# Another order for the loads and matmuls of the prologue, and half of the query copies moved to GpSimd

### Which function is being tuned?

```python
def rmsnorm(x, g):
    y = x * lax.rsqrt(jnp.mean(x * x, axis=-1, keepdims=True) + 1e-6)
    return y * g

hn = rmsnorm(x, ln_mix_pre)
q, k, v = split(hn @ w_qkv, 3)                  # 16 heads of 64
z = einsum('bhqd,bhkd->bhqk', q, k) / 8         # strictly causal
log_stay = where(before, log_sigmoid(-z), 0)
log_pass = cumsum(log_stay, reverse) - log_stay
a = where(before, exp(log_sigmoid(z) + log_pass), 0)
x = x + rmsnorm((a @ v) @ w_o, ln_mix_post)
hn = rmsnorm(x, ln_ffn_pre)
x = x + rmsnorm((silu(hn @ w_g) * (hn @ w_u)) @ w_down, ln_ffn_post)
```

### Which lines change?

The unit list puts both value units ahead of the query units, and query unit 0 is used after five value slices. The mean squares are then taken after all values with query units 3 to 7 still to come. The value copies and their low parts move between the query splits and ahead of the split of key unit 0; all second halves of the keys come after the query transposes. ScalarE runs one small Sigmoid at the start. It copies each half head of the high queries once, and GpSimd makes the second copy from SBUF.

```diff
--- before.py
+++ after.py
@@ -51,7 +51,7 @@
 
 V_UNITS = KT // VKT
 GU_UNITS = KT * 2 * CHUNK // D
-UNITS = [("v", 0, 0), ("q", 0), ("q", 1), ("v", 0, 1)] + [("q", kt) for kt in range(2, KT)] + [("k", 0), ("k", 1)]
+UNITS = [("v", 0, u) for u in range(V_UNITS)] + [("q", kt) for kt in range(KT)] + [("k", 0), ("k", 1)]
 for _q in range(1, VQ):
     UNITS += [("k", 2 * _q)] + [("v", _q, u) for u in range(V_UNITS)] + [("k", 2 * _q + 1)]
 UNITS += [("o", p) for p in range(PAIRS)]
@@ -201,6 +201,7 @@
 
         x_pair = [sem(f"x_pair{i}") for i in range(KT // 2)]
         x_late = sem("x_late")
+        table_ready = sem("table_ready")
         v_first = sem("v_first")
         raw_in = [sem(f"raw_in{b}") for b in range(RING)]
         gain_in = sem("gain_in")
@@ -233,6 +234,7 @@
         qT_full = sem("qT_full")
         q_hi_done = sem("q_hi_done")
         q_lo_done = sem("q_lo_done")
+        q_copied = sem("q_copied")
         k_full = sem("k_full")
         k_scaled = sem("k_scaled")
         k_hi = sem("k_hi")
@@ -373,17 +375,12 @@
             sp.dma_start(raw[:, 0, v_cols(0)], units[0, :, v_cols(0)]).then_inc(v_first, 16)
             load_x(0, slice(NT // 2, NT), x_late)
             sp.dma_start(raw[:, 0, v_cols(1)], units[0, :, v_cols(1)]).then_inc(raw_in[0], 16)
-            load_unit(INDEX["q", 0])
-            load_unit(INDEX["q", 1])
             load_x(1, every, x_pair[1])
             load_unit(INDEX["v", 0, 1])
-            load_unit(INDEX["q", 2])
             load_x(2, every, x_pair[2])
-            load_unit(INDEX["q", 3])
-            load_unit(INDEX["q", 4])
+            load_unit(INDEX["q", 0])
             load_x(3, every, x_pair[3])
-            load_unit(INDEX["q", 5])
-            for n in range(INDEX["q", 6], INDEX["o", 6]):
+            for n in range(INDEX["q", 1], INDEX["o", 6]):
                 load_unit(n)
 
 
@@ -439,48 +436,58 @@
                 act.wait_ge(v_full, NT * q + t + 1)
                 if q:
                     act.wait_ge(av_done, QUARTER * q)
-                else:
-                    act.wait_ge(rstd_done, 1)
                 nc.scalar.activation(v_parts(t)[0], v_bank(q, t), ACT.Copy, scale=rstd[:, t:t + 1]).then_inc(v_hi, 1)
 
             act.dma_start(gain[:, :], g_mix_pre).then_inc(gain_in, 16)
 
 
+            act.wait_ge(consts, 2)
+            nc.scalar.activation(ss[:, 5:6], mhalf[:, 0:1], ACT.Sigmoid).then_inc(table_ready, 1)
             act.wait_ge(gain_in, 16)
             tokens_high(0)
             values_high(0)
             for i in range(1, 4):
                 tokens_high(i)
             values_high(1)
-            for kt in range(KT):
-                if kt == 2:
-                    values_high(2)
-                    values_high(3)
-                if 2 <= kt + 1 < KT:
-                    tokens_high(kt + 3)
+            square(0)
+            square(1)
+            tokens_high(4)
+            tokens_high(5)
+            values_high(2)
+            values_high(3)
+            square(2)
+            tokens_high(6)
+            tokens_high(7)
+            split_hi(INDEX["q", 0])
+            square(3)
+            tokens_high(8)
+            tokens_high(9)
+            split_hi(INDEX["q", 1])
+            split_hi(INDEX["q", 2])
+            for kt in range(4, KT):
+                square(kt)
+            for kt in range(3, 7):
                 split_hi(INDEX["q", kt])
-                square(kt)
+            act.wait_ge(rstd_done, 1)
+            v_high(0, 0)
+            v_high(0, 1)
+            split_hi(INDEX["q", 7])
+            for t in range(2, NT):
+                v_high(0, t)
             split_hi(INDEX["k", 0])
-
             act.wait_ge(q_part, KT)
-            act.wait_ge(rstd_done, 1)
             for c in range(2):
                 nc.scalar.activation(q_sb[:, cols(c)], OB[c][:, :], ACT.Copy, scale=rstd[:, 0:1]).then_inc(q_moved, 1)
-            for t in range(4):
-                v_high(0, t)
             for c in range(2):
                 act.wait_ge(rb_full, c + 1)
                 nc.scalar.activation(rstd_b[:, cols(c)], OB[c][:, :], ACT.Copy).then_inc(rb_done, 1)
-            for t in range(4, NT):
-                v_high(0, t)
 
             split_hi(INDEX["k", 1])
             for b in range(2):
                 act.wait_ge(qT_full, b + 1)
                 for h in range(2):
-                    for rows in (OTHER[h], OWN[h]):
-                        copy = nc.scalar.activation(q_hi2[rows, 4 * b:4 * b + 4, h, :], four(ZB[b][OWN[h], :]), ACT.Copy)
-                    copy.then_inc(q_hi_done, 1)
+                    nc.scalar.activation(q_hi2[OWN[h], 4 * b:4 * b + 4, h, :], four(ZB[b][OWN[h], :]),
+                                         ACT.Copy).then_inc(q_hi_done, 1)
 
             def k_high(p, c):
                 act.wait_ge(k_scaled, 2 * p + c + 1)
@@ -615,6 +622,12 @@
 
             pool.wait_ge(ms_done, 1)
             nc.gpsimd.tensor_tensor(rstd[:, 0:NT], ms[:, 0:NT], mhalf[:, :], ALU.pow).then_inc(rstd_done, 1)
+            for b in range(2):
+                for h in range(2):
+                    pool.wait_ge(q_hi_done, 2 * b + h + 1)
+                    nc.gpsimd.tensor_copy(q_hi2[OTHER[h], 4 * b:4 * b + 4, h, :],
+                                          q_hi2[OWN[h], 4 * b:4 * b + 4, h, :].bitcast(F32)).then_inc(q_copied, 1)
+
             pool.wait_ge(k_lo, 2 * PAIRS)
             pool.wait_ge(gains_in, 32)
             nc.gpsimd.tensor_tensor(gg[:, :], g_post[:, :], g_ffn[:, :], ALU.mult).then_inc(gg_ready, 1)
@@ -679,23 +692,38 @@
             for i in range(1, 4):
                 tokens_low(i)
             values_low(1)
-            for kt in range(KT):
-                if kt == 2:
-                    values_low(2)
-                    values_low(3)
-                if 2 <= kt + 1 < KT:
-                    tokens_low(kt + 3)
-                split_lo(INDEX["q", kt])
-                if kt:
-                    add_square(kt)
-            split_lo(INDEX["k", 0])
+            add_square(1)
+            tokens_low(4)
+            tokens_low(5)
+            values_low(2)
+            values_low(3)
+            add_square(2)
+            tokens_low(6)
+            tokens_low(7)
+            split_lo(INDEX["q", 0])
+            add_square(3)
+            tokens_low(8)
+            tokens_low(9)
+            split_lo(INDEX["q", 1])
+            split_lo(INDEX["q", 2])
+            for kt in range(4, KT):
+                add_square(kt)
+            split_lo(INDEX["q", 3])
+            split_lo(INDEX["q", 4])
             dve.wait_ge(ms_full, 1)
             nc.vector.tensor_scalar_add(ms[:, 0:NT], MSB[:, 0:NT], EPS).then_inc(ms_done, 1)
+            split_lo(INDEX["q", 5])
+            split_lo(INDEX["q", 6])
             dve.wait_ge(rstd_done, 1)
+            v_low(0, 0)
+            split_lo(INDEX["q", 7])
             for t in range(NT):
                 nc.vector.tensor_scalar(spread[:, t * P:(t + 1) * P], ident[:, :], 0.0, rstd[:, t:t + 1],
                                         ALU.mult, ALU.add).then_inc(spread_done, 1)
-            for t in range(4):
+            for t in range(1, 4):
+                v_low(0, t)
+            split_lo(INDEX["k", 0])
+            for t in range(4, NT):
                 v_low(0, t)
 
             for b in range(2):
@@ -755,8 +783,6 @@
             k_scale(0, 1)
             for c in range(2):
                 k_low(0, c)
-            for t in range(4, NT):
-                v_low(0, t)
             dve.wait_ge(consts, 6)
             dve.wait_ge(zeros, 2)
             for e in range(HEADS - 2):
@@ -958,12 +984,15 @@
             warm(WARM)
             for kt in range(KT):
                 first_values(kt)
-                q_unit(kt)
+                if kt >= 4 and kt < KT - 1:
+                    q_unit(kt - 4)
             pe.wait_ge(sq_added, KT - 1)
             for t in range(NT):
                 mm = nc.tensor.matmul(MSB[:, t:t + 1], sq_sum[:, t * P:(t + 1) * P], one[:, :], start=True, stop=True)
             mm.then_inc(ms_full, 1)
-            k_tiles(0, 0, range(0, 6))
+            for kt in range(3, KT):
+                q_unit(kt)
+            k_tiles(0, 0, range(0, 5))
             for c in range(2):
                 pe.wait_ge(spread_done, 4 * c + 4)
                 pe.wait_ge(q_moved, c + 1)
@@ -971,8 +1000,7 @@
                     t = 4 * c + i
                     mm = nc.tensor.transpose(OB[c][:, i * P:(i + 1) * P], spread[:, t * P:(t + 1) * P], ident[:, :])
                 mm.then_inc(rb_full, 1)
-            k_tiles(0, 0, range(6, KT))
-            k_tiles(0, 1, range(0, 2))
+            k_tiles(0, 0, range(5, KT))
             pe.wait_ge(v_lo, 4)
             for b in range(2):
                 pe.wait_ge(q_moved, b + 1)
@@ -980,7 +1008,7 @@
                     p = 4 * b + i
                     mm = nc.tensor.transpose(ZB[b][:, i * P:(i + 1) * P], q_sb[:, p * P:(p + 1) * P], ident[:, :])
                 mm.then_inc(qT_full, 1)
```

(3 more changed lines are left out.)

### What did one profiled run look like?

The page is one execution under the profiler, slowest core; times in us unless marked ns, Lnnn a source line. Parts: engine busy times, 40 slices in busy tenths (PEclk is TensorE's granted clock), DMA queues, the critical chain, the costliest instruction groups (busy, mean ns, idle before and its releaser), DMA issues.

```text
span 410.4 us, 5366 instructions; the slowest of 8 cores (403.7 to 410.4 us)
## 1 busy us (share of the span) xinstructions
PE 366.6 (89%) x2051; PEld 314.7 (77%) x2051; DVE 305.7 (75%) x433; ACT 221.4 (54%) x336; POOL 10.4 (3%) x17
## 2 busy tenths in 40 slices
PE   4799998987999897999989899977777899999994
PEld 2689987766999775999867899865555688888883
DVE  1599367999521999531799732699999999999984
ACT  3696288565212664221765211757547678876851
POOL 3000010000000000000000000001001000000000
PEclk9899999999899999799999899989989999999999
DMA  7996401121000131000121000076999999999901
GB/s 217 327 295 196 144 12 43 51 102 53 0 2 2 51 102 54 0 2 2 46 93 66 2 2 0 2 264 251 302 302 339 327 317 317 354 343 322 335 20 51
DMA packets 19609, 58.54 MB, mean 143 GB/s; under 512 B 1920, under 2 KB 6272, under 8 KB 19584
## 3 DMA queue, kind: packets, MB, share of 16 engines
q1 hardware_dynamic: 19296, 57.68, 42.5%
q10 hardware_dynamic: 288, 0.53, 0.6%
HBM read 57.68 MB, written 0.52 MB: 142 GB/s over the span
## 4 chain that ended last, share of the span: by engine, by line
PE 34%; DVE 31%; issue 24%; ACT 5%; DMA 3%; SPq 1%; POOL 0%; POOLq 0%; DVEq 0%; ACTq 0%
DVE stay L729 9%; PE bank L881 9%; PE bank L882 8%; PE bank L883 8%; DVE w_lo L629 5%; DVE AT L722 4%; DMA x_in<-in_xT 3%; DVE kk L715 3%; DVE A L734 3%; PE bank L1018 2%; DVE k_tmp L674 2%; ACT stay L494 1%; PE bank L920 1%; PE bank L919 1%; PE bank L918 1%
## 5 line engine op out<-in xcount | busy, mean ns | idle before, releaser
L881 PE MATMUL bank<-w_hi,hnT_hi 128*128 128x256 f32 (+1 forms) x208 | 63.1, 303 | 3.3 <-DVE w_lo L629 3.1
L882 PE MATMUL bank<-w_lo,hnT_hi 128*128 128x256 f32 (+1 forms) x208 | 62.4, 300 | 0.0
L883 PE MATMUL bank<-w_hi,hnT_lo 128*128 128x256 f32 (+1 forms) x208 | 62.2, 299 | 0.0
L881 PE MATMUL bank<-hnT_hi,w_hi 128*128 128x512 f32 x128 | 51.2, 400 | 1.2 <-DVE q_lo L709 1.2
L629 DVE TENSOR_TENSOR w_lo_f<-raw_f,w_hi 128x1024 fp32r<-128x1024 f32 x42 | 49.1, 1219 | 1.6 <-ACT w_hi L414 1.6
L883 PE MATMUL bank<-hnT_hi,w_lo 128*128 128x512 f32 x128 | 50.0, 391 | 0.0
L882 PE MATMUL bank<-hnT_lo,w_hi 128*128 128x512 f32 x128 | 49.9, 390 | 0.0
L729 DVE TENSOR_TENSOR_SCAN stay<-stay,diag_one 128x1024 f32<-128x1024 f32 x16 | 36.6, 2288 | 14.1 <-ACT A L496 13.9
L414 ACT ACTIVATE w_hi<-raw 128x1024 fp32r<-128x1024 f32 x42 | 43.6, 1059 | 6.1 <-PE bank L883 5.5
L666 DVE SCALAR_TENSOR_TENSOR V<-bank,rstd,V 128x128 fp32r<-128x128 f32 x64 | 18.7, 345 | 37.5 <-ACT V L444 37.4
L881 PEld LDWEIGHTS bank<-w_hi,hnT_hi 128*128 128x128 f32 x208 | 41.9, 202 | 4.2 <-DVE w_lo L629 3.9
(11 more groups left out here) (119 smaller groups left out, 736.3 us busy)
## 6 DMA issues: line engine op xcount, KB each, us to landing
raw<-in_units SPq DMA_DIRECT2D x43, 512.0 KB, 6.1
raw_f<-in_units SPq DMA_DIRECT2D x42, 512.0 KB, 12.0
raw_e<-in_units SPq DMA_DIRECT2D x12, 512.0 KB, 14.6
x_in<-in_xT SPq DMA_DIRECT2D x3, 1024.0 KB, 9.9
x_in<-in_xT SPq DMA_DIRECT2D x2, 512.0 KB, 5.8
raw<-in_units SPq DMA_DIRECT2D x2, 256.0 KB, 7.2
g_post<-in_mix_post SPq DMA_DIRECT2D x1, 512.0 KB, 7.0
g_ffn<-in_ffn_pre SPq DMA_DIRECT2D x1, 512.0 KB, 8.9
```

The source lines that it names most:

```text
L881: nc.tensor.matmul(dst, a_hi_, b_hi, start=start, stop=False)
L882: nc.tensor.matmul(dst, a_hi_, b_lo, start=False, stop=False)
L883: return nc.tensor.matmul(dst, a_lo_, b_hi, start=False, stop=stop)
```

### How fast was the old version?

| | |
|---|---|
| time, median of 3 runs | 411.21 us (410.95 to 412.34) |
| time of the profiled execution | 412.16 us |
| its span on the slowest core | 410.4 us (all cores: 403.7 to 410.4) |
| TensorE matmuls busy | 366.6 us, 89% |
| VectorE busy | 305.7 us, 75% |
| ScalarE busy | 221.4 us, 54% |
| GpSimd busy | 10.4 us, 3% |
| TensorE busy in 0-10, 10-20, 20-30, 30-40, 40-50, 50-60, 60-70 us | 4.72, 8.09, 8.66, 10.00, 10.00, 10.00, 8.85 us |
| granted clock in the same stretches | 0.96, 0.87, 1.00, 1.00, 1.00, 1.00, 1.00 |

### Faster or slower?

Change in run time: +0.75%.

The changed kernel takes 413.86 us (median of 20 runs, 411.85 to 439.31) against 411.31 us for the kernel before (median of 20, 409.34 to 435.96). The ratio is 1.0075, with a 95% interval of 1.0055 to 1.0095: about 3.1 us slower. The widest times of both come from executions in which one die was disturbed; all ratios here leave those out.

A forecast was written before the change was run, and what follows sets the result against it. TensorE was taken to pace the prologue: 4.3 us go, 5.4 come less unlisted small gaps, so the heads' loop starts between 0.8 us sooner and 0.8 later. Forecast 411.3 us, range 409.3 to 413.4.

The forecast's parts named there:

- The new waits: Prologue, TensorE: query units 5 and 7 wait about 1 us each, key unit 0, split last, about 3 us.
- 3.1 us for low weights: Prologue: TensorE's wait for low weights while loads arrived late goes, 3.1 us, of which 0.4 us is left.
- the 5.4 counted: Prologue: 5.4 us come, from waits at query units 5 and 7 and ahead of key unit 0.
- The second pair of token slices: Prologue loads: landed at 17.54 us, should land about 3 us sooner with 1 MB of query units behind it.
- 4.3 us gone: Prologue: TensorE's waits for low weights and low queries that go, 4.3 us in sum.
- some unlisted small gaps that close: Prologue: taken off the 5.4 us that come, with no size of their own given.
- the strongest way to slower: Ahead of the keys: clock falls in the 3 us stall, or GpSimd's four copies outlast the key matmuls; 413.3 us.
- the 1.2 us of waiting for low queries: Prologue: TensorE's 1.2 us wait goes, with four query copies for eight and 5.6 us of key matmuls over them.
- The table load: Start of the kernel: ScalarE's table load is hidden behind a load; no size given.

### Why was the prediction wrong?

It said 411.3 us, about no change. The kernel became 3.1 us slower, 413.86 us.

**The main cause** is that three waits of TensorE, 4.8 us on every core, are added where the query units now stand together: 1.1 us each ahead of query units 5 and 7, 2.6 us ahead of key unit 0. Splitting key unit 0 earlier on ScalarE and VectorE took the 2.6 us away and brought the time from 1.0075 to 0.9996 (0.9952 to 1.0039) of the kernel before. With two more slots for query units 5 and 6 as well, the waits fell to 0.4 us and the time to 0.992 (0.9895 to 0.9945).

**The new waits were sized right.** The prediction said about 1, 1 and 3 us for the three waits; the trace has 1.11, 1.11 and 2.59.

**The step that failed is the first term of what goes, "3.1 us for low weights".** The prediction counted the time that TensorE had waited for low weights while loads came late as a gain. That is the wait of the one core of the page. Over the eight cores of the same execution it was 1.1, 2.9, 0.7, 0.2, 4.0, 1.1, 3.1 and 0.8 us, median 1.1. It depends on when loads land, which differs from core to core, while the new waits hang on the fixed order of three engines and are the same on all. So a loss on every core was set against a gain that five of the eight had for 1.1 us or less. At the median over the cores, 1.1 us of it and 1.15 us for the low queries went, 2.25 in place of 4.3; and 4.8 us came with 0.4 us of waiting for token slices (0 to 1.8), near the 5.4 counted. That is 2.95 us more. Measured core by core from the first value matmul to the first sigmoid, the median went from 59.35 to 62.50 us, 3.15 more. The second pair of token slices did come sooner as said, by 3.5 us at the median for about 3.

**A second step failed with it: what was left over was written off.** The prediction's own terms, 4.3 us gone and 5.4 come, add up to 1.1 us slower. It took this back to about nothing by "some unlisted small gaps that close", which no row priced. There were none to close: on the page's core TensorE was idle for 4.4 us between 10 and 70 us, and the two waits already counted are 4.3 of them. All idle time of TensorE from the first value matmul to the first sigmoid, averaged over the cores, went from 2.9 us in the kernel before to 5.8 us in the changed one.

**The clock was named as the strongest way to slower, and it came.** The prediction named a fall of TensorE's clock in the wait ahead of the keys, but gave it no term in the sum. Behind the 2.6 us wait, half of the cores fell to the lower of the two levels, 0.50 (1.2 GHz in place of 2.4), for about 3.4 us, and the key stretch took 5.5 to 5.8 us there in place of 4.2. With 11 filler matmuls in the wait, no core fell. The Trainium skill, "TensorE: Matmul & The Clock Gate", Part 1, says that the default state is throttled and activity releases it; the traces agree, 1.00 on all eight cores from 53 to 58 us with the wait filled, against 0.66 to 0.74 on four of them with it empty. That the fall alone sets 1.6 us of the whole time was not shown: the kernel with these fillers came to 1.0062 (1.0037 to 1.0086), not clearly under 1.0075.

**The metric takes the slowest core, and the sum was made for one.** The first sigmoid came 1.7 us later at the median and 3.35 us later on the latest core, 72.90 in place of 69.55 us. The second number is near the 3.1 us measured, but in part by luck: after it the cores still differ by 5 us up to the end. The latest core of the trace had the waits, the low clock and 1.8 us of waiting for token slices. Over all cores the mean span grew by 2.4 us.

**The query copies.** That the 1.2 us of waiting for low queries would go was right. It was the key matmuls placed over the copies that did it: with all eight copies back on ScalarE, TensorE still waited for none of them.

**The table load.** The prediction said of ScalarE's table load at the start only that it is hidden behind a load, and gave it no term; the change moves it ahead of the first tokens. In the kernel before, that held on three cores: on core 6, ScalarE still stood idle for 0.88 us between the first token copy and the weights. On the other five the copy of the weights followed the token copy without a wait, so there the 1.28 us may have been on the path. The median first value matmul came at 8.59 us in place of 9.38, but arrival times differ by more than that between cores, and no run isolates the load. The Trainium skill, "ScalarE: Activation LUTs", What ACT_TABLE_LOAD costs, gives about 2.66 us for a switch to another table set, of which 1283 ns are the instruction. The trace agrees on the instruction, 1.28 us; no run here shows the rest.

### What carries over to other kernels?

When a wait goes and another comes, ask of each whether it hangs on arrivals or on the order of the engines. Read the first from all cores before it is entered in a sum, since the slowest core sets the time; the second strikes every core in full. And leave nothing of a sum to gaps that no row shows: the engine's idle time in the stretch says how much there is to close. When units that share two slots are put next to each other, their split time comes onto the path, and the split that the next stage starts with belongs right behind the last one, not behind work that is wanted later. Here the change became 0.8% faster than the kernel before, but only once both were mended.

### What did the runs show of the hardware?

An idle time of 2.6 us of TensorE, with two of 1.1 us in the 7 us ahead of it, brought the clock to 0.50 on four of eight cores in one execution of the changed kernel and on seven in one of the kernel with all eight query copies on ScalarE. With query units 5 and 6 in slots of their own, which cut the two shorter ones to 0.4 us in all and left the 2.6 us, it fell on six of eight, so the shorter ones aren't needed for it. On the other cores, with the same instructions and the same waits, it stayed at 1.00; what decides between them is not shown. The fall did not come with the first matmul behind the wait on every core: on one of the four of the changed kernel it had come by then, on the others three to six matmuls still ran at full pace (0.23 us apart). It lasted about 3.4 us. Idle times of 1.1 us alone, as in the kernel with the early key split, left it at 1.00 on all cores.

GpSimd's copies of 64x512 elements, with source and target on different partitions, took 2.63 us busy for four. The four on ScalarE that they follow took 2.45 us, and GpSimd ended 0.8 us behind them.
